# Low halves written over the raw weight pieces, with loads gated by the matmuls

## What was changed

The ring of low halves takes the address of the raw ring: `w_lo` of a piece is written over the raw piece, element by element. The high halves get six slots in place of three, in the room that the old `w_lo` left. A load now waits for the matmuls of the piece six back, and a split may run up to six pieces ahead. The places of the splits move later in the order of pieces: up to two or three more pieces are split ahead of silu and ahead of the turned hidden tile. The first pieces of each stage are still split three at a time (`AHEAD`).

```diff
-SPLIT = 3
+SPLIT = 6
+AHEAD = 3
...
-        raw = sb("raw", [P, RAW, PK, COLS])
+        landing = ExitStack()
+        raw = sb("raw", [P, RAW, PK, COLS], F32, landing)
+        landing.close()
+        w_lo = sb("w_lo", [P, RAW, PK, COLS], F32R)
         w_hi = sb("w_hi", [P, SPLIT, PK, COLS], F32R)
-        w_lo = sb("w_lo", [P, SPLIT, PK, COLS], F32R)
...
         def splits_before_turn(s):
-            return first_piece(1) + 4 if s == 0 else min(first_piece(s) + 7, FFN_PIECES)
+            return first_piece(1) + 7 if s == 0 else min(first_piece(s) + 10, FFN_PIECES)
...
                 if not isinstance(n, int) or n >= RAW or not isinstance(job, int):
-                    sp.wait_ge(lo_ready, job * FFN_PIECES + n - RAW + 1)
+                    sp.wait_ge(piece_used, job * FFN_PIECES + n - RAW + 1)
                 sp.dma_start(raw[:, n % RAW, :, :], src).then_inc(landed[n % RAW], 16)
...
                 else:
-                    split_until(after + SPLIT)
+                    split_until(after + AHEAD)
                     keep_turned(k + 1, 1)
...
                 for s in range(STEPS):
                     last = first_piece(s) + 3
-                    split_until(base + last + 3, job)
+                    split_until(base + min(last + 5, FFN_PIECES), job)
                     act.wait_ge(piece_used, pieces + (base + last + 1))
                     act.activation(sil[:], gates_of(s), ACT.Silu).then_inc(s_of["silu"], 1)
                     split_until(base + splits_before_turn(s), job)
...
             def start_job(j):
-                split_at[0] = J0 + SPLIT if is_first(j) else J0
-                split_until(J0 + SPLIT, j)
+                split_at[0] = J0 + AHEAD if is_first(j) else J0
+                split_until(J0 + AHEAD, j)
...
                 for s in range(STEPS):
-                    split_until(J0 + first_piece(s) + 6, j)
+                    split_until(J0 + min(first_piece(s) + 8, FFN_PIECES), j)
                     act.wait_ge(piece_used, j * FFN_PIECES + (J0 + first_piece(s) + 4))
                     act.activation(sil[:, 0, :], ps[:, 2 * (s % 2), :], ACT.Silu).then_inc(fj["silu"], 1)
-                    split_until(J0 + min(first_piece(s + 1) + 4, FFN_PIECES - 1), j)
+                    split_until(J0 + min(first_piece(s + 1) + 6, FFN_PIECES), j)
                     act.wait_ge(fj["turned"], j * STEPS + s + 1)
                     act.activation(hT_hi[:, 0, 0, :], ps[:, 2 * (s % 2), :], ACT.Copy).then_inc(fj["hT_hi"], 1)
...
-                    dve.tensor_tensor(w_lo[:, n % SPLIT], raw[:, n % RAW], w_hi[:, n % SPLIT].bitcast(F32),
+                    dve.tensor_tensor(w_lo[:, n % RAW], raw[:, n % RAW], w_hi[:, n % SPLIT].bitcast(F32),
                                       ALU.subtract).then_inc(lo_ready, 1)
...
                 for s in range(STEPS):
                     last = first_piece(s) + 3
-                    split_until(base + last + 3, job)
+                    split_until(base + min(last + 5, FFN_PIECES), job)
                     dve.wait_ge(s_of["silu"], steps + s + 1)
                     dve.tensor_tensor(hid[:], sil[:], ups_of(s), ALU.mult).then_inc(s_of["hid"], 1)
                     split_until(base + splits_before_turn(s), job)
...
-                split_at[0] = J0 + SPLIT if is_first(j) else J0
+                split_at[0] = J0 + AHEAD if is_first(j) else J0
                 split_until(J0 + pieces_first, j)
                 if not is_first(j):
...
-            def product(out, hi, lo, slot, b, start, stop):
-                wh, wl = w_hi[:, slot, b, :], w_lo[:, slot, b, :]
+            def product(out, hi, lo, n, b, start, stop):
+                wh, wl = w_hi[:, n % SPLIT, b, :], w_lo[:, n % RAW, b, :]
                 pe.matmul(out, hi, wh, start=start, stop=False)
                 pe.matmul(out, hi, wl, start=False, stop=False)
...
                     last = product(ps[:, bank + half, :], hT_hi[:, buf, t, b * P:(b + 1) * P],
-                                   hT_lo[:, buf, t, b * P:(b + 1) * P], n % SPLIT, b,
+                                   hT_lo[:, buf, t, b * P:(b + 1) * P], n, b,
                                    s == 0 and b == 0, s == STEPS - 1 and b == PK - 1)
```

More of the change, by code:

```diff
@@ L538, in attention @@
                                        ).then_inc(s["pT_ready"], 1)
-                    if u < SPLIT:
+                    if u < AHEAD:
                         split_until(following + u + 1)
@@ L614, in _ @@
                 act.activation(gate[:, t, :], logit[:, t, :], ACT.Exp, bias=neg_top[:, t:t + 1]).then_inc(logits_exp, 1)
-            split_until(J0 + SPLIT)
+            split_until(J0 + AHEAD)
             act.preload_act_table(ACT.Silu)
@@ L817, in attention @@
                         dve.tensor_tensor(lo, src, hi, ALU.subtract).then_inc(s["o_split"], 1)
-                    if 1 <= u <= SPLIT:
+                    if 1 <= u <= AHEAD:
                         split_until(following + u)
@@ L989, in narrow_job @@
             def narrow_job(j):
-                start_job(j, SPLIT)
+                start_job(j, AHEAD)
                 dve.sem_inc(pick2_ready, 4)
@@ L1071, in token_blocks @@
                     tok = slice(t * P, (t + 1) * P)
-                    last = product(ps[:, bank, :], act_hi[:, c, tok], act_lo[:, c, tok], n % SPLIT, b,
+                    last = product(ps[:, bank, :], act_hi[:, c, tok], act_lo[:, c, tok], n, b,
                                    c == 0, c == KC - 1)
@@ L1224, in _ @@
                             wh = w_hi[:, n % SPLIT, b, m * P:(m + 1) * P]
-                            wl = w_lo[:, n % SPLIT, b, m * P:(m + 1) * P]
+                            wl = w_lo[:, n % RAW, b, m * P:(m + 1) * P]
                             pe.matmul(o, wh, act_hi[:, c, :], start=(c == 0), stop=False)
```

## What the kernel has to compute

```python
def swiglu(h, w_gate, w_up, w_down):
    return (jax.nn.silu(h @ w_gate) * (h @ w_up)) @ w_down        # 1024 -> 3584 -> 1024

# layer 0: h += norm(neighborhood_attention(norm(h)));  h += norm(swiglu(norm(h)))
# layer 1: h += norm(axial_gqa(norm(h)));               h += norm(moe_swiglu(norm(h)))

def moe_swiglu(h, w_router, w_gate, w_up, w_down):                # 8 experts, the best 2 of each token
    top_vals, top_idx = lax.top_k(ht @ w_router, TOP_K)
    gates = jax.nn.softmax(top_vals, axis=-1)
    gate_full = jnp.sum(jax.nn.one_hot(top_idx, N_EXPERTS) * gates[..., None], axis=1)
    for e in range(N_EXPERTS):
        y = y + gate_full[:, e:e + 1] * swiglu(ht, w_gate[e], w_up[e], w_down[e])
```

## Baseline

| | before |
|---|---|
| median of three runs | 1710.25 us (1708.67 to 1712.02) |
| span of the profiled execution | 1710.4 us |
| TensorE busy | 1610.8 us (94%) |
| VectorE busy | 1187.7 us (69%) |
| ScalarE busy | 980.4 us (57%) |
| DMA rate over the span | 254 GB/s |
| chain that ended last | TensorE 85%, VectorE 8%, ScalarE 3%, issue 2%, DMA 2% |

### Profiler output for the unedited kernel

The page is one execution under the profiler, slowest core; times in us unless marked ns, Lnnn a source line. Parts: engine busy times, 40 slices in busy tenths (PEclk is TensorE's granted clock), DMA queues, the critical chain, the costliest instruction groups (busy, mean ns, idle before and its releaser), DMA issues.

```text
span 1710.4 us, 20121 instructions
## 1 busy us (share of the span) xinstructions
PE 1610.8 (94%) x7688; PEld 1325.8 (78%) x7689; DVE 1187.7 (69%) x935; ACT 980.4 (57%) x841; POOL 41.6 (2%) x32
## 2 busy tenths in 40 slices
PE   3998999999887999999998999999999999999997
PEld 2977888887676887888886887887887887887885
DVE  3665544446755887445444887987987987987986
ACT  3365444335564775334433776776776776776774
POOL 4400000000000000000000000000000000000000
PEclk7999999999896999999999999999999999999999
DMA  9741655555222997555554998998998998998993
GB/s 263 259 142 50 198 197 177 193 195 172 99 74 87 346 369 274 180 184 195 191 182 145 325 369 296 362 386 286 368 374 292 370 368 298 370 372 294 371 370 119
DMA packets 216391, 434.69 MB, mean 254 GB/s; under 512 B 6928, under 2 KB 7056, under 8 KB 216320
## 3 DMA queue, kind: packets, MB, share of 16 engines
q1 hardware_dynamic: 214032, 425.81, 70.7%
q0 software_dynamic: 2288, 7.87, 1.8%
HBM read 432.60 MB, written 1.05 MB: 254 GB/s over the span
## 4 chain that ended last, share of the span: by engine, by line
PE 85%; DVE 8%; ACT 3%; issue 2%; DMA 2%; ACTq 0%; SPq 0%; DVEq 0%
PE ps L1049 26%; PE ps L1051 25%; PE ps L1050 25%; DVE w_lo L696 4%; DMA raw<-in_na_w_qkv 2%; ACT w_hi L424 1%; PE ps L1410 1%; PE ps L1304 1%; PE ps L1303 1%; PE ps L1149 1%; PE ps L1186 1%; PE ps L1163 1%; DVE nrm L978 1%; DVE sc L810 1%; DVE sc L794 1%
## 5 line engine op out<-in xcount | busy, mean ns | idle before, releaser
L696 DVE TENSOR_TENSOR w_lo<-raw,w_hi 128x2048 fp32r<-128x2048 f32 x404 | 938.1, 2332 | 369.6 <-ACT w_hi L424 368.9
L424 ACT ACTIVATE w_hi<-raw 128x2048 fp32r<-128x2048 f32 x404 | 771.9, 1914 | 331.0 <-PE ps L1051 296.9
L1049 PE MATMUL ps<-w_hi,act_hi 128*128 128x512 f32 x1376 | 546.0, 397 | 21.1 <-DVE w_lo L696 9.6
L1051 PE MATMUL ps<-w_hi,act_lo 128*128 128x512 f32 x1376 | 538.8, 392 | 0.0
L1050 PE MATMUL ps<-w_lo,act_hi 128*128 128x512 f32 x1376 | 538.7, 392 | 0.0
L1049 PEld LDWEIGHTS ps<-w_hi,act_hi 128*128 128x128 f32 x1376 | 260.2, 189 | 80.2 <-DVE w_lo L696 10.6
L1051 PEld LDWEIGHTS ps<-w_hi,act_lo 128*128 128x128 f32 x1376 | 260.1, 189 | 55.6
L1050 PEld LDWEIGHTS ps<-w_lo,act_hi 128*128 128x128 f32 x1376 | 260.4, 189 | 52.3
L1049 PE MATMUL ps<-w_hi,hT_hi 128*128 128x512 f32 x616 | 241.5, 392 | 1.8 <-DVE hT_lo L1002 1.4
L1051 PE MATMUL ps<-w_hi,hT_lo 128*128 128x512 f32 x616 | 239.9, 389 | 0.0
L1050 PE MATMUL ps<-w_lo,hT_hi 128*128 128x512 f32 x616 | 239.7, 389 | 0.0
(11 more groups left out here) (150 smaller groups left out, 967.5 us busy)
## 6 DMA issues: line engine op xcount, KB each, us to landing
raw<-in_moe_w_gate SPq DMA_DIRECT2D x112, 1024.0 KB, 6.6
raw<-in_moe_w_up SPq DMA_DIRECT2D x112, 1024.0 KB, 6.9
raw<-in_moe_w_down SPq DMA_DIRECT2D x112, 1024.0 KB, 6.9
raw<-in_ffn_w_gate SPq DMA_DIRECT2D x14, 1024.0 KB, 5.0
raw<-in_ffn_w_up SPq DMA_DIRECT2D x14, 1024.0 KB, 5.1
raw<-in_ffn_w_down SPq DMA_DIRECT2D x14, 1024.0 KB, 5.0
raw<-in_na_w_qkv SPq DMA_DIRECT2D x12, 1024.0 KB, 17.7
raw<-in_gqa_w_qkv SPq DMA_DIRECT2D x6, 1024.0 KB, 5.3
```

The source lines that it names most:

```text
L424: act.activation(w_hi[:, n % SPLIT], raw[:, n % RAW], ACT.Copy).then_inc(hi_ready, 1)
L696: dve.tensor_tensor(w_lo[:, n % SPLIT], raw[:, n % RAW], w_hi[:, n % SPLIT].bitcast(F32), ALU.subtract).then_inc(lo_ready, 1)
L1049: pe.matmul(out, hi, wh, start=start, stop=False)
L1051: return pe.matmul(out, lo, wh, start=False, stop=stop)
```

## On the chip

New time over old: 1.0112, so slower.

The changed kernel took 1728.37 us, median of four runs (1725.41 to 1734.28), against 1709.77 us for the kernel before (four runs too): a ratio of 1.0112, 95% interval 1.0091 to 1.0132. The profiled execution has a span of 1732.5 us, 22.1 us more than that of before. It is the slowest of the four runs, 5.9 us above their median, so the trace overstates the loss somewhat.

The account below looks back on a forecast made before the run. TensorE was taken to set the pace in the seven one-tile expert jobs. Waits of 14 us (hT_lo) and 9 us (hid), less 2 us gain, made 21 us; a few taken off gave 1727 us, range 1706 to 1750.

Parts of the forecast that it names:

- splitting further ahead wins little: Main matmuls, whole kernel: TensorE waited only 9.6 us for a low half, so splitting further ahead has little to win.
- The 1 to 3 us of gain: At the ends of stages: the change gains 1 to 3 us, taken as 2 us in the sum.
- The wait for hT_lo: Middle steps of one-tile jobs: hT_lo ready after 11.7 us, needed after about 11.3; 0.4 us lost in about 35 steps, 14 us.
- the landing: Middle steps: a load lands 6.9 us after the end of the piece whose slot is reused, first term of 11.7 us.
- the slower TensorE: Whole sum: a slower TensorE asks less of the DMA, landings shorten, so a few us come off the 21 us.
- The two-tile stages: In these stages a piece takes twice as long, so the same sum has room; no loss forecast.
- The wait for hid at a job's start: Job starts: hid stands behind four low halves, 9.5 us, against three pieces' 8.2; 1.3 us in seven jobs, 9 us.
- A gate that matters only through the order of the splits: Loads wait for matmuls six pieces back; costs counted only where splits precede hT_lo or hid, none for the gate itself.
- The total: Whole kernel: likeliest 1727 us, range 1706 to 1750; slower by over 0.2% given 0.67.

## Review

### Why the number was right and the account only half

The main cause, in numbers: the change took nothing off the path, as TensorE already had its halves in time (9.6 us of waits for a low half in 1710), and it put two things on it. One is that loads now start when the matmuls six pieces back end, so that at three job starts, where code is fetched, weight loads are under way and TensorE starts 1.7 to 2.5 us later. That gate alone, in the kernel before, made 1710.63 us into 1718.99. The other is that silu and the turned hidden tile were put behind more splits: with the old places back the changed kernel took 1720.48 us, against 1728.37.

- **That splitting further ahead wins little: right, as far as it was tried.** With loads gated by the matmuls and the splits in their old places, the kernel with six slots for high halves took 1720.48 us and the one with three 1718.99. With the fifth load of each expert also held back until TensorE has passed the scatter of the job before, six slots took 1709.93 us against 1710.63 for the kernel before, the same within 0.1%. The 1 to 3 us of gain that I gave the change did not show.
- **The wait for hT_lo, forecast at 0.4 us in 35 steps, 14 us: the mechanism was right, its size too large.** In the profiled execution TensorE waited 7.9 us for `hT_lo` in nine places, of which 1.4 us at the end of the last job stood there before. The mis-sized term was the landing: I put in 6.9 us from the median of before, and the median after is 5.3 us. It is the gate that shortens it, not the slower TensorE for which I took off a few us: with the gate alone changed in the kernel before, the median is 5.2 to 5.3 us too. With a landing of 5.3 us, the load, high half, low half and `hT_lo` take 10.1 us from the end of the piece whose slot is reused, and TensorE needs `hT_lo` only after 11.3, so such a step does not wait. The waits come from the landings of 6.3 us and more. One job had three between 7.4 and 8.0 us, and it lost 7 us. The sum was also rounded up: 11.70 - 11.36 is 0.34 us, which over 35 steps is 12 us and not 14, though a low half of 2.33 us, as the profile's mean has it, in place of 2.21 puts more than that back. The two-tile stages were forecast to have room, and no wait for `hT_lo` stands there.
- **The wait for hid at a job's start, forecast at 1.3 us in seven jobs, 9 us: right in kind, too large.** It was 3.0 us: 0.9 us at the start of three jobs, those that no code fetch holds up, and 0.2 us in a last step. Here and at `hT_lo` together I forecast 23 us, where putting the places of the splits back gave 7.9.
- **A gate that matters only through the order of the splits: this step failed.** I took the gate as harmless wherever the splits have room. With the places of the splits put back, the rest of the change still cost 9.9 us. At three job starts (of the third, the fourth and the last expert) code is fetched, and weight loads are now under way at that time. Most of the instruction packets come behind 1.0 to 1.5 MB of weights, TensorE starts 1.7 to 2.5 us later, 6.4 us in all, and at two of these starts it then runs at half clock for a while. At the fourth expert the granted clock is 0.91 over 20 us, where it was 1.00 before, up to 1.8 us more, and at the last it is 0.68 over 5 us, 1.6 us more. Three other starts with 1.5 MB of weights under way, but no instruction packet, lost nothing. Holding the fifth load back until TensorE has passed its scatter gave 10.6 us back, all of it.
- **The total, 1727 us against 1728.37 us measured, is close since the two errors cancel:** steps too dear by about 15 us, job starts left out with about 10, and a gain of 2 us and a deduction of about 4 us that did not show. That they cancel is luck.

Two pages bear on this. The Trainium skill, "Runtime: NRT & Kernel Launch", section "Instruction fetch mechanics", says that a taken branch to code outside the window that is held "forces a DMA fetch of the target page before execution can continue". By that rule a stall stands at each change of code; this trace agrees, with two to four instruction packets at each of the three starts that lost time and none at those that did not, and shows besides that TensorE starts later when loads are in flight: 8.18 us behind the scatter with the splits in their old places, and 5.51 with the fifth load held back as well. The Trainium skill, "TensorE: Matmul & The Clock Gate", section "HAM oscillation — how this bites in real kernels", says that waits for DMA between matmuls can throw TensorE back to its lower clock; here the 4.06 us wait at the start of the fourth expert was followed by a fall, and the 1.60 us wait there in the kernel before was not. At the last expert a 3.21 us wait was followed by one in the changed kernel, and one of 3.22 us, with the places of the splits put back, was not.

### What to carry to other kernels

Before a buffer is shared so that a load starts later, look at what else the DMA has to bring at that time: at a jump to new code a full ring of landed weights and an idle DMA were worth 10.6 us more here than loads in flight. In an engine that works in order, count the pieces between one link of the step's chain and the next, not only how far ahead the last one is: a split that runs further ahead is not free. Here moving both places cost 7.9 us, and moving one of the two 19 and 22 us. And when an interval between issue and landing is taken from a profile for another schedule, ask whether it would be the same in the new one.

### What the runs showed of the hardware

- A 1 MB load of expert weights landed in 6.6 to 6.9 us (medians) when its issue followed the splits, and in 5.3 us when it followed the matmuls, at nearly the same mean rate (254 and 250 GB/s). With this wait of the loads alone changed, in the kernel before, it was 5.2 to 5.3 us. That the 1.6 us between them was time behind other loads is inferred, not shown.
- With 386 GB/s of weights moving, the first instruction packet of a job came about 3.9 us behind the start of the scatter, and without them about 1.3 us. The profile does not name the engine that a packet is for; that it is TensorE's is inferred from its first matmul, which follows the second packet by 0.9 us in both kernels. Whether the fetch waited in a queue or was asked for later was not tried.
- Half clock: matmuls of 512 columns began 0.42 us apart (1070.91, then 1071.33) behind the 4.06 us wait, with a granted clock of 0.66 over those 5 us, where they begin 0.23 us apart at full clock. These are the 1.2 GHz and the 2.4 GHz level.
